# Hybrid decoder layer on 8 cores: the last stream entry in three parts, the last four down tiles in banks of their own, the copies by tokens among the up groups, 1 KB left unused behind each HBM row of the stream

## The chip, the cores and the metric

The kernel runs on the 8 cores of one Trainium2 chip. Each core computes 64 of the 512 tokens, and no core sends anything to another. A time is the device time of the slowest core in microseconds. A profiled execution gives, besides, a span for each core, from its first to its last instruction.

## What is computed

One decoder layer with `DEPTH` 1 on x of 512 tokens by 1024 channels, all in fp32, and a final norm:

```
mod = silu(c) @ w_mod + b_mod                      # 6 x 1024: shift, scale, gate, twice
h = modulate(rms_norm(x, g_mix), shift_m, scale_m)
q, k, v, u, vs, gate_a, gate_s = split(h @ w_in)
y_attn = moba_attention(q, k, v) @ w_attn_br
y_sgu = spatial_gating(gelu(u), gelu(vs), ...) @ w_sgu_br
merged = sigmoid(gate_a) * y_attn + sigmoid(gate_s) * y_sgu
x = x + gate_m * (merged @ w_out)
h = modulate(rms_norm(x, g_ffn), shift_f, scale_f)
act, lin = split(causal_dwconv(h @ w_up, w_conv, b_conv))     # 2 x 2816
x = x + gate_f * ((silu(act) * lin) @ w_down)
return rms_norm(x, g_final)
```

The change lies in how the weights come from HBM and in the last three lines.

## The kernel before

**The stream.** All weights lie in HBM as one tensor `stream` of 83 entries. An entry is 1 MB: 128 rows (one for each SBUF partition) of 8 KB, row behind row without a gap. It holds two tiles of 128x1024 fp32. SyncE (`sp`) issues the entries in order, `load` (L250 to L254), each as one DMA into a slot of `ring`, which has 16 slots; from the 17th entry on it first waits until both tiles that lay in the slot have been used (`tile_done`, counted by TensorE, and `mod_used`, counted by VectorE). The two tiles of an entry can be weights for TensorE or rows of `w_mod`, which VectorE multiplies and sums itself (`sum_mods`, L423).

**Up and down.** The channel-mixing part runs in 11 groups `g` (`UP_GROUPS`). For a group TensorE multiplies four up tiles (`dense`, L620, 128 matmul records), ScalarE begins the convolution from the PSUM bank (`begin_conv`, L379), VectorE adds the two other taps (`add_taps`, L577), ScalarE applies silu (L385) and VectorE multiplies to `glu` (`gate_glu`, L586). On VectorE `add_taps(g)` stands ahead of `gate_glu(g - 1)`. Two groups behind (`BEHIND`), TensorE multiplies the group's two down tiles (`down`, L803): each tile of `glu` against 1024 columns, as two matmuls of 512 columns that write partitions 0 to 63 and 64 to 127 of `DOWN_BANK`. All 22 down tiles add up in that one bank, which then holds 64 tokens by 1024 channels as 128 rows of 512. The stream's last two entries, 81 and 82, hold the four down tiles of groups 9 and 10, which come after the last up group.

**What is spread over tokens.** The last steps work with tokens on partitions, so the residual x (`own`), the gate `gate_f` and the gain `g_final` have to be laid out by tokens too. GpSimd builds diagonals (`diagonal`, L302), TensorE multiplies them into the banks 3, 4 and 5 (`spread_own_and_gain` during groups 0 to 3, `spread_gate`, L795, during groups 6 to 9), and ScalarE copies the three banks to `own_tok`, `gate_tok` and `gain_tok` (L395), all three at the last up group, between two silus.

**The end.** When all tiles are done VectorE forms down times gate (L603, two halves of 256 columns), adds the residual (L606, two halves); ScalarE squares and sums the halves (L401); TensorE adds the sums of partition p and p + 64 (L829); ScalarE takes the root (L404), VectorE its reciprocal (L609) and then the product of x, 1/root and gain (L611, two halves); SyncE stores each half (L269).

## Time and profile before

| | us |
|---|---|
| time, median of 2 runs (287.09 and 287.23) | 287.16 |
| time of the profiled execution | 286.88 |
| span of its slowest core (core 1) | 284.1 |
| span of all cores, lowest to highest | 281.9 to 284.1 |
| TensorE busy, core 1 | 227.4 (80%) |
| VectorE busy | 124.7 (44%) |
| ScalarE busy | 60.4 (21%) |
| busy share of the DMA engines in 37 of 40 slices, in tenths | 9 |

A busy TensorE is not TensorE at its peak, since its records overlap. An fp32 matmul of the program stands as two records in the trace. `PE` is TensorE's matmul, `PEld` its weight load, `DVE` VectorE, `ACT` ScalarE, `POOL` GpSimd, `SP` SyncE. Idle time called "issue" has no release in the trace.

### The profile page before, as it was taken

What the parts mean: (1) busy time and instruction counts of PE and PEld (TensorE: products, weight loads), DVE (VectorE), ACT (ScalarE), POOL (GpSimd) and SP (SyncE); (2) the same over time, 40 slices, a digit from 0 to 9 for tenths busy, and PEclk for the clock granted to TensorE, in tenths of its full rate; (3) what the DMA queues carried; (4) which work ended last, traced back from release to release, by engine and by line L of the source; (5) the groups of instructions that cost most, each with busy time, mean ns of one, the idle gap of its engine ahead of it and who ended that gap; (6) DMA issues with size and microseconds to landing.
All of it is one profiled execution on the core that took longest, in us unless ns stands there. A gap on an engine that the chain in (4) does not pass through costs nothing.

```text
span 284.1 us, 7107 instructions; the slowest of 8 cores (281.9 to 284.1 us)
## 1 busy us (share of the span) xinstructions
PE 227.4 (80%) x3160; PEld 152.1 (54%) x3160; DVE 124.7 (44%) x327; ACT 60.4 (21%) x141; POOL 12.5 (4%) x28
## 2 busy tenths in 40 slices
PE   5226999999999996698867557475989989989981
PEld 1003444444454245587667557474877767767730
DVE  1799452549991424573641211314556222211233
ACT  2622111111212016123312011210412222222151
POOL 1200000000000000000051000000000500000000
PEclk9999999999999999979997999687788888888887
DMA  6999999999999999999999999999999999999921
GB/s 164 296 331 341 344 332 352 335 347 305 362 347 320 355 336 336 333 345 333 339 339 341 328 348 328 345 318 346 322 341 335 350 338 336 341 351 321 323 91 37
DMA packets 13219, 90.43 MB, mean 318 GB/s; under 512 B 1475, under 2 KB 1859, under 8 KB 2566
## 3 DMA queue, kind: packets, MB, share of 16 engines
q1 hardware_dynamic: 13190, 89.99, 93.9%
q8 instruction: 24, 0.39, 0.7%
q14 instruction: 5, 0.04, 0.1%
HBM read 89.73 MB, written 0.26 MB: 317 GB/s over the span
## 4 chain that ended last, share of the span: by engine, by line
PE 77%; issue 12%; DVE 4%; DMA 4%; SPq 1%; ACT 1%; DVEq 0%
PE bank L620 34%; PE bank L658 11%; PE bank L662 10%; PE bank L803 9%; DMA ring<-stream 4%; PE bank L681 3%; PE bank L682 3%; PE bank L690 1%; DVE rstd L455 1%; PE bank L705 1%; PE bank L638 1%; DVE ring L423 1%; PE bank L717 1%; PE bank L790 1%; PE bank L777 1%
## 5 line engine op out<-in xcount | busy, mean ns | idle before, releaser
L620 PE MATMUL bank<-h,ring 128*64 128x66 f32 x2176 | 85.1, 240 | 19.5 <-issue 16.3
L620 PEld LDWEIGHTS bank<-h,ring 128*64 128x64 f32 x2176 | 79.9, 153 | 28.7 <-issue 28.4
L423 DVE CUSTOM_DVE_ANT_0 ring<-ring,c_act 128x1024 f32<-128x1024 f32 x48 | 56.7, 1219 | 28.8 <-DMA ring<-stream 28.8
L577 DVE SCALAR_TENSOR_TENSOR conv<-bank,cols,conv 128x64 f32<-128x64 f32 x88 | 18.9, 278 | 60.3 <-ACT conv L379 59.9
L658 PE MATMUL bank<-h,ring 128*128 128x512 f32 x64 | 31.7, 642 | 6.2 <-ACT h L321 6.2
L379 ACT ACTIVATE conv<-bank,cols 128x64 f32<-128x64 f32 x44 | 14.2, 403 | 71.4 <-PE bank L620 71.4
L662 PE MATMUL bank<-ring,h 128*128 128x512 f32 x64 | 28.8, 592 | 0.0
L803 PE MATMUL bank<-ring,glu 128*64 128x512 f32 x88 | 26.4, 700 | 1.2 <-issue 1.2
L658 PEld LDWEIGHTS bank<-h,ring 128*128 128x128 f32 x64 | 13.1, 207 | 24.3 <-issue 24.3
L662 PEld LDWEIGHTS bank<-ring,h 128*128 128x128 f32 x64 | 12.2, 190 | 15.4 <-issue 15.4
L321 ACT ACTIVATE h<-h,mod,gain 128x512 f32<-128x512 f32 x8 | 6.5, 813 | 43.1 <-DVE h L458 43.1
L803 PEld LDWEIGHTS bank<-ring,glu 128*64 128x64 f32 x88 | 8.9, 157 | 9.7 <-issue 9.6
L620 PE MATMUL bank<-merged,ring 128*64 128x66 f32 x256 | 8.5, 222 | 5.8 <-issue 5.3
L620 PEld LDWEIGHTS bank<-merged,ring 128*64 128x64 f32 x256 | 8.0, 137 | 6.3 <-issue 5.6
L302 POOL TENSOR_SCALAR kT<-ident,cols 128x128 f32<-128x128 f32 x8 | 4.7, 603 | 130.9 <-DVE gain L433 130.9
L502 DVE CUSTOM_DVE_ANT_0 probs<-bank,mask 66x512 f32<-66x512 f32 x8 | 5.2, 683 | 11.1 <-PE bank L638 11.1
L681 PE MATMUL bank<-ring,h 128*128 128x512 f32 x16 | 9.0, 644 | 0.0
L682 PE MATMUL bank<-ring,h 128*64 128x512 f32 x16 | 8.6, 618 | 0.0
L620 PE MATMUL bank<-u,ring 128*64 128x66 f32 x128 | 6.2, 254 | 2.3 <-issue 2.3
L344 ACT COPY probsT<-bank 128x264 f32<-128x264 f32 x8 | 2.6, 382 | 25.4 <-PE bank L638 25.4
L302 POOL TENSOR_SCALAR kT<-ident,mod 128x128 f32<-128x128 f32 x8 | 4.7, 603 | 69.5 <-DVE mod L429 69.5
L549 DVE SCALAR_TENSOR_TENSOR own<-bank,mod,own 128x66 f32<-128x66 f32 x8 | 2.3, 285 | 11.2 <-PE bank L620 11.2
(118 smaller groups left out, 174.9 us busy)
## 6 DMA issues: line engine op xcount, KB each, us to landing
ring<-stream SPq DMA_DIRECT2D x83, 1024.0 KB, 32.6
h<-xT SPq DMA_DIRECT2D x4, 512.0 KB, 7.4
spatial<-w_near SPq DMA_DIRECT2D x1, 297.0 KB, 32.2
out<-v SPq DMA_DIRECT2D x2, 128.0 KB, 1.8
spatial<-w_far SPq DMA_DIRECT2D x1, 148.5 KB, 29.6
cols<-columns SPq DMA_DIRECT2D x1, 127.0 KB, 9.0
c_act<-c SPq DMA_DIRECT2D x1, 4.0 KB
few<-few_in SPq DMA_DIRECT2D x1, 6.1 KB
```

What stands on the lines that cost most here:

```text
L302: pool.tensor_scalar(diagonal[:, of * KC + c], ident[:], source[:, at + c:at + c + 1], None, ALU.mult) \
L321: act.activation(h[:, k], h[:, k], ACT.Identity, scale=gain[:, 0, k:k + 1], bias=mod[:, SHIFT_M + k:SHIFT_M + k + 1]).then_inc(h_ready, 1)
L379: act.activation(conv[:, g % 3, j], turned(UP_BANKS[g % 4])[:, j, HALO:], ACT.Identity, scale=cols[:, C_WCONV + 2 * 2 * FC + at:C_WCONV + ...
L423: dve.tensor_tensor_reduce(w, w, c_act[:], 1.0, 0.0, ALU.mult, ALU.add, mod_sum[:, MODS[i]:MODS[i] + 1]) \
L502: dve.tensor_tensor_reduce(probs[:, e], bank[e][:ROWS], mask[:], -1.0, -MASKED, ALU.add, ALU.min, small[:ROWS, 8 + e:9 + e]).then_inc(scor ...
L577: ins = dve.scalar_tensor_tensor(out=conv[:, g % 3, j], in0=turned(UP_BANKS[g % 4])[:, j, tap:tap + OWN], scalar=cols[:, at:at + 1], in1=c ...
L620: ins = pe.matmul(to[at], w[:, at], moving, start=first, stop=last)
L658: ins = pe.matmul(bank[c][:], w[:, c * P:(c + 1) * P], h[:, k], start=k == 0, stop=k == KC - 1)
L662: ins = pe.matmul(bank[4 + n][:], h[:, k, n * P:(n + 1) * P], w[:, N:], start=k == 0, stop=k == KC - 1)
L681: pe.matmul(bank[4][:], h[:, k, :P], w, start=k == 0, stop=k == KC - 1)
L682: ins = pe.matmul(bank[5][:LATER], h[:, k, P:WINDOW], w, start=k == 0, stop=k == KC - 1)
L803: ins = pe.matmul(bank[DOWN_BANK][OWN * e:OWN * (e + 1)], glu[:, f], tile_at(t)[:, e * N:(e + 1) * N], start=f == 0, stop=f == FC - 1)
```

## The change

Four things, each visible in the diff.

1. **1 KB behind each row.** The host pads each 8 KB row of `stream` by `GAP` = 256 floats. The entries that are loaded are still 8 KB for each partition, but rows now begin 9 KB apart in HBM. Nothing of the padding is read.
2. **The last entry in three DMAs.** Tile 116 whole (4 KB a row), then the two halves of tile 117 (2 KB a row each), with a semaphore for each. The columns of the last four down tiles are laid out on the host so that a half of a tile holds output columns n*256 to n*256 + 255 of both partition halves.
3. **The last four down tiles in own banks.** `DOWN_BANK` now takes 18 tiles. The last four write banks 4 and 5 (`LAST_BANKS`), free again once the gate and the gain have been copied: bank 4 the first 256 columns of each partition half, bank 5 the second, each matmul 256 columns wide. VectorE multiplies and adds the sum of the first 18 tiles ahead of them (`summed_but_last`), and takes what the last four gave half by half (`last_done`). The gain is multiplied in (`scaled`) while the root is being found, and after the reciprocal VectorE scales half 0 while ScalarE scales half 1.
4. **The copies among the up groups.** `spread_gate` runs during groups 5 to 8 and the three copies of ScalarE stand in groups 5, 6 and 9.

The diff, cut to its core:

```diff
@@
 SLOTS = 16
+GAP = 256
@@
 DOWN_BANK, OWN_BANK, GATE_BANK, GAIN_BANK = 2, 3, 4, 5
+LAST = 2
+LAST_BANKS = (GATE_BANK, GAIN_BANK)
+HALVES = [slice(n * N // 2, (n + 1) * N // 2) for n in range(2)]
@@
         own_tok, gate_tok, gain_tok, final = (v[:, n] for n in range(4))
+        scaled = kT[:, 0]
@@
         landed = [sem(f"landed{n}") for n in range(SLOTS)]
+        last_landed = [sem(f"last_landed{n}") for n in range(3)]
@@
         spread_saved = sem("spread_saved")
-        out_ready = sem("out_ready")
+        summed_but_last = sem("summed_but_last")
+        last_done = sem("last_done")
+        rstd_ready = sem("rstd_ready")
+        out_ready = [sem(f"out_ready{n}") for n in range(2)]
@@
                         sp.wait_ge(mod_used if of == "mod" else tile_done, m + 1)
-                sp.dma_start(ring[:, entry % SLOTS], stream[entry]).then_inc(landed[entry % SLOTS], 16)
+                slot = entry % SLOTS
+                if entry < len(STREAM) // PAIR - 1:
+                    sp.dma_start(ring[:, slot], stream[entry, :, :PAIR * TILE]).then_inc(landed[slot], 16)
+                else:
+                    for n, part in enumerate((slice(0, TILE), slice(TILE, TILE + N), slice(TILE + N, 2 * TILE))):
+                        sp.dma_start(ring[:, slot, part], stream[entry, :, part]).then_inc(last_landed[n], 16)
@@
             for n in range(2):
-                part = slice(n * N // 2, (n + 1) * N // 2)
-                sp.wait_ge(out_ready, n + 1)
-                sp.dma_start(out[:, part], final[:, part]).then_inc(out_landed, 16)
+                sp.wait_ge(out_ready[n], 1)
+                sp.dma_start(out[:, HALVES[n]], final[:, HALVES[n]]).then_inc(out_landed, 16)
@@
                     silu(g - 1)
-                if g == UP_GROUPS - 1:
-                    act.wait_ge(spread_done, KC)
-                    for to, b in ((own_tok, OWN_BANK), (gate_tok, GATE_BANK), (gain_tok, GAIN_BANK)):
+                for at, spread, to, b in ((5, KC, own_tok, OWN_BANK), (6, KC, gain_tok, GAIN_BANK), (9, 2 * KC, gate_tok, GATE_BANK)):
+                    if g == at:
+                        act.wait_ge(spread_done, spread)
...
             load_root()
-            for n in range(2):
-                half = slice(n * N // 2, (n + 1) * N // 2)
+            for n, half in enumerate(HALVES):
...
                 .then_inc(own_root_ready, 1)
+            act.wait_ge(rstd_ready, 1)
+            act.activation(final[:, HALVES[1]], scaled[:, HALVES[1]], ACT.Copy, scale=small[:, 15:16]).then_inc(out_ready[1], 1)
@@
                         add_bias(GATE_F, KC).then_inc(mod_ready, 1)
-            wait_tiles(dve, TILES)
+            wait_tiles(dve, DOWN_AT[-LAST])
             dve.wait_ge(spread_saved, 3)
-            halves = [slice(n * N // 2, (n + 1) * N // 2) for n in range(2)]
-            for half in halves:
-                ins = dve.tensor_tensor(final[:, half], bank[DOWN_BANK][:, half], gate_tok[:, half], ALU.mult)
+            then(dve.tensor_tensor(final, bank[DOWN_BANK][:], gate_tok, ALU.mult))
+            dve.tensor_tensor(own_tok, own_tok, final, ALU.add).then_inc(summed_but_last, 1)
+            dve.wait_ge(summed_but_last, 1)
+            for n, half in enumerate(HALVES):
+                dve.wait_ge(last_done, n + 1)
+                then(dve.tensor_tensor(final[:, half], bank[LAST_BANKS[n]][:, :N // 2], gate_tok[:, half], ALU.mult))
+                dve.tensor_tensor(final[:, half], final[:, half], own_tok[:, half], ALU.add).then_inc(down_in, 1)
+            for n, half in enumerate(HALVES):
+                dve.wait_ge(down_in, n + 1)
+                ins = dve.tensor_tensor(scaled[:, half], final[:, half], gain_tok[:, half], ALU.mult)
             then(ins)
-            for half in halves:
-                dve.tensor_tensor(final[:, half], final[:, half], own_tok[:, half], ALU.add).then_inc(down_in, 1)
-            dve.wait_ge(down_in, 2)
             dve.wait_ge(own_root_ready, 2)
-            then(dve.reciprocal(small[:, 15:16], small[:, 14:15]))
-            for half in halves:
-                dve.scalar_tensor_tensor(out=final[:, half], in0=final[:, half], scalar=small[:, 15:16], in1=gain_tok[:, half],
-                                         op0=ALU.mult, op1=ALU.mult).then_inc(out_ready, 1)
+            dve.reciprocal(small[:, 15:16], small[:, 14:15]).then_inc(rstd_ready, 1)
+            dve.wait_ge(rstd_ready, 1)
+            dve.tensor_scalar(final[:, HALVES[0]], scaled[:, HALVES[0]], small[:, 15:16], None, ALU.mult).then_inc(out_ready[0], 1)
@@
                 pe.matmul(by_tokens(OWN_BANK, c), own[:, c, HALO:], ident[:], start=True, stop=True)
-                pe.matmul(by_tokens(GAIN_BANK, c), ones[:, :OWN], diagonal[:, c], start=True, stop=True)
+                pe.matmul(by_tokens(GAIN_BANK, c), ones[:, :OWN], diagonal[:, c], start=True, stop=True).then_inc(spread_done, 1)
@@
                         ins = pe.matmul(bank[DOWN_BANK][OWN * e:OWN * (e + 1)], glu[:, f], tile_at(t)[:, e * N:(e + 1) * N],
-                                        start=f == 0, stop=f == FC - 1)
+                                        start=f == 0, stop=f == FC - 2 * LAST - 1)
@@
                         spread_own_and_gain(c)
-                    elif g >= 6 and c - 12 < KC:
-                        spread_gate(c - 12)
-            for g in range(UP_GROUPS - BEHIND, UP_GROUPS):
+                    elif g >= 5 and c - 10 < KC:
+                        spread_gate(c - 10)
+            for g in range(UP_GROUPS - BEHIND, UP_GROUPS - LAST):
                 down(g)
+            pe.wait_ge(spread_saved, 3)
+            for f in range(FC - 2 * LAST, FC):
+                t = DOWN_AT[f // 2] + f % 2
+                pe.wait_ge(glu_ready, f // 2 + 1)
+                if t < TILES - 2:
+                    wait_landed(pe, ("tile", t))
+                elif t == TILES - 2:
+                    pe.wait_ge(last_landed[0], 16)
+                for n in range(2):
+                    if t == TILES - 1:
+                        pe.wait_ge(last_landed[1 + n], 16)
+                    for e in range(2):
+                        at = n * N + e * (N // 2)
+                        ins = pe.matmul(bank[LAST_BANKS[n]][OWN * e:OWN * (e + 1), :N // 2], glu[:, f],
+                                        tile_at(t)[:, at:at + N // 2], start=f == FC - 2 * LAST, stop=f == FC - 1)
+                    if t == TILES - 1:
+                        ins.then_inc(last_done, 1)
+                if t < TILES - 1:
+                    ins.then_inc(tile_done, 1)
             pe.wait_ge(pair_built, 2)
-            pe.wait_ge(spread_saved, 1)
@@
         tiles[DOWN_AT[g]:DOWN_AT[g] + 2] = a("w_down")[0].reshape(FC, P, TILE)[2 * g:2 * (g + 1)]
+    last = tiles[DOWN_AT[-LAST]:].reshape(2 * LAST, P, 2, 2, N // 2)
+    tiles[DOWN_AT[-LAST]:] = last.transpose(0, 1, 3, 2, 4).reshape(2 * LAST, P, TILE)
...
         "c": a("c"),
-        "stream": np.stack([w_modT[MODS[n]] if kind == "mod" else tiles[n] for kind, n in STREAM])
-                    .reshape(-1, PAIR, P, TILE).transpose(0, 2, 1, 3).reshape(-1, P, PAIR * TILE),
+        "stream": np.pad(np.stack([w_modT[MODS[n]] if kind == "mod" else tiles[n] for kind, n in STREAM])
+                         .reshape(-1, PAIR, P, TILE).transpose(0, 2, 1, 3).reshape(-1, P, PAIR * TILE),
+                         ((0, 0), (0, 0), (0, GAP))),
```

On TensorE, at the end of the program before: the last four down tiles, of which the last two lie in entry 82 (`landed2`).

```order
L803 MATMUL bank2<-ring,glu 64x512 [waits landed1,glu_ready]
L803 MATMUL bank2<-ring,glu 64x512
L803 MATMUL bank2<-ring,glu 64x512 [waits landed1]
L803 MATMUL bank2<-ring,glu 64x512
L803 MATMUL bank2<-ring,glu 64x512 [waits landed2,glu_ready]
L803 MATMUL bank2<-ring,glu 64x512
L803 MATMUL bank2<-ring,glu 64x512 [waits landed2]
L803 MATMUL bank2<-ring,glu 64x512
```

The same place of the changed kernel, from the second of the four tiles on.

```order
L859 MATMUL bank4<-ring,glu 64x256 [waits landed1,glu_ready]
L859 MATMUL bank4<-ring,glu 64x256
L859 MATMUL bank5<-ring,glu 64x256 x2
L859 MATMUL bank4<-ring,glu 64x256 [waits last_landed0,glu_ready]
L859 MATMUL bank4<-ring,glu 64x256
L859 MATMUL bank5<-ring,glu 64x256 x2
L859 MATMUL bank4<-ring,glu 64x256 [waits last_landed1,glu_ready]
L859 MATMUL bank4<-ring,glu 64x256
L859 MATMUL bank5<-ring,glu 64x256 [waits last_landed2]
```

Each matmul has become two of half the width, and the last tile's two halves wait for a DMA each. On VectorE, the rows from the last `glu` to the end, before (`v` holds `final`, `own_tok`, `gate_tok` and `gain_tok`):

```order
L603 TENSOR_TENSOR v<-bank2,v 128x256 [waits spread_saved,tile_done]
L603 TENSOR_TENSOR v<-bank2,v 128x256
L606 TENSOR_TENSOR v<-v 128x256 [waits dve_order]
L606 TENSOR_TENSOR v<-v 128x256
L609 RECIPROCAL small<-small 128x1 [waits own_root_ready,down_in]
L611 SCALAR_TENSOR_TENSOR v<-v,small 128x256 [waits dve_order]
L611 SCALAR_TENSOR_TENSOR v<-v,small 128x256
```

And now (`kT` holds `scaled`):

```order
L619 TENSOR_TENSOR v<-bank2,v 128x512 [waits spread_saved,tile_done]
L620 TENSOR_TENSOR v<-v 128x512 [waits dve_order]
L624 TENSOR_TENSOR v<-bank4,v 128x256 [waits last_done,summed_but_last]
L625 TENSOR_TENSOR v<-v 128x256 [waits dve_order]
L624 TENSOR_TENSOR v<-bank5,v 128x256 [waits last_done]
L625 TENSOR_TENSOR v<-v 128x256 [waits dve_order]
L628 TENSOR_TENSOR kT<-v 128x256 [waits down_in] x2
L631 RECIPROCAL small<-small 128x1 [waits own_root_ready,dve_order]
L633 TENSOR_SCALAR v<-kT,small 128x256 [waits rstd_ready]
```

Two operations of 512 columns have moved ahead of the last tiles, the product with the gain has moved ahead of the reciprocal, and one half of the last product has left for ScalarE.

## Rows read from the trace of the kernel before

**Rows 1.** the page's second part, core 1: GB/s moved in 40 equal slices

```profile
GB/s 164 296 331 341 344 332 352 335 347 305 362 347 320 355 336 336 333 345 333 339 339 341 328 348 328 345 318 346 322 341 335 350 338 336 341 351 321 323 91 37
```

**Rows 2.** the page's third and sixth parts: bytes; issues, KB each, us to landing

```profile
HBM read 89.73 MB, written 0.26 MB: 317 GB/s over the span
...
ring<-stream SPq DMA_DIRECT2D x83, 1024.0 KB, 32.6
...
out<-v SPq DMA_DIRECT2D x2, 128.0 KB, 1.8
```

**Rows 3.** table of windows, core 1: window, length, engines' busy us, PE clock, DMA share, GB/s

```profile
3.00:10.00 7.00, 3.68 (x4) 1.06 (x4) 3.25 (x5) 1.26 (x2) 0.00 (x0) 1.00 0.98 264
15.00:60.00 45.00, 38.50 (x81) 16.50 (x82) 27.12 (x58) 6.73 (x9) 0.00 (x0) 1.00 1.00 341
...
180.00:220.00 40.00, 31.68 (x641) 28.42 (x643) 18.28 (x59) 8.60 (x24) 0.30 (x1) 0.77 1.00 334
```

**Rows 4.** the same table for two shorter windows

```profile
63.00:72.00 9.00, 9.00 (x22) 3.98 (x21) 7.38 (x15) 0.82 (x1) 0.00 (x0) 1.00 0.97 320
72.00:90.00 18.00, 18.00 (x162) 9.17 (x160) 14.50 (x26) 4.40 (x7) 0.00 (x0) 1.00 1.00 343
```

**Rows 5.** view of the cores: span and mean granted TensorE clock

```profile
core 1: 284.1 us, clock 0.911
...
core 6: 284.0 us, clock 0.887
```

**Rows 6.** core 6, chain that ended last, window 262 to 285: start us, us, what

```profile
233.46 33.52 DMA ring<-stream
...
272.56 0.21 DVE glu L586
...
272.82 2.33 PE bank L803 x8
...
275.24 2.34 PE bank L803 x8
...
277.60 0.77 DVE v L603 x2
...
280.84 0.48 DVE v L611
```

**Rows 7.** core 6, timeline, 276 to 285: start us, us, engine line op out<-in

```profile
278.39 0.76 DVE L606 TENSOR_TENSOR v<-v 128x256 f32<-128x256 f32 x2
...
279.27 0.40 ACT L401 ACTIVATE vs_squares<-v 128x256 f32<-128x256 f32 x1
...
280.28 0.26 ACT L404 ACTIVATE small<-bank,eps 128x1 f32<-128x1 f32 x1 [0.52 <-PE bank L829]
280.64 0.16 DVE L609 RECIPROCAL small<-small 128x1 f32<-128x1 f32 x1 [1.49 <-ACT small L404]
...
281.35 0.82 SPq L269 DMA_DIRECT2D out<-v  x2
```

**Rows 8.** table of windows, core 6, where the stream ends

```profile
272.00:274.00 2.00, 1.85 (x10) 0.46 (x8) 1.05 (x5) 1.80 (x3) 0.00 (x0) 0.81 0.10 41
274.00:275.00 1.00, 1.00 (x6) 0.08 (x2) 0.00 (x0) 0.41 (x2) 0.00 (x0) 0.81 0.04 16
```

**Rows 9.** core 1, timeline: the down matmuls of the last four tiles and before

```profile
272.06 0.28 DVE L586 TENSOR_TENSOR glu<-conv 128x128 f32<-128x128 f32 x1
...
272.25 5.41 PE L803 MATMUL bank<-ring,glu 128*64 128x512 f32 x18 [1.18 <-issue]
```

**Rows 10.** core 1, timeline of GpSimd: the diagonals of the gate

```profile
219.70 4.66 POOL L302 TENSOR_SCALAR kT<-ident,mod 128x128 f32<-128x128 f32 x8 [69.55 <-DVE mod L429]
```

**Rows 11.** groups by form, core 1: count, busy us, mean ns, idle before

```profile
L385 ACT ACTIVATE conv<-conv 128x128 f32<-128x128 f32 x11 | 3.5, 316 | 0.2 <-DVE conv L577 0.2
...
L395 ACT COPY v<-bank 128x512 f32<-128x512 f32 x3 | 1.6, 611 | 0.0
...
L492 DVE TENSOR_SCALAR vs<-vs,small 128x512 f32<-128x512 f32 x1 | 0.5, 487 | 0.0
```

## The prediction

> **What bounds the kernel now.** I read the page's second and third parts first. From the third of 40 slices to the 38th the DMA engines move between 305 and 364 GB/s and never pause [rows 1], and the 89.7 MB that the core reads come almost all from 83 entries of 1 MB, which take 32.6 us from issue to landing [rows 2]. An entry is issued some ten entries before it is needed, so the queue is never empty. The windows say the same: 341, 334 and 343 GB/s with a DMA share of 1.00, whether TensorE runs at 2.4 GHz (granted 1.00) or mostly at 0.81 (0.77 on average in the third window), [rows 3, 4]. So up to about 272 us nothing that an engine does sets the time. The stream does: 83 entries are 87.0 MB, which at 338 GB/s (about the mean of the long windows) are 257 us, and 1% of rate is 2.6 us.
>
> Behind the stream lies a tail that depends on the engines. The chain on core 6, whose span is within 0.1 us of the slowest [rows 5], shows it: an entry's DMA, the last `glu`, two down tiles from 272.82 to 275.15, two more from 275.24 to 277.58, and then VectorE's first product at 277.60 [rows 6]. The gap at 275.2 is the wait for entry 82: in the window 274 to 275 the DMA engines still move 16 GB/s, and nothing behind it [rows 8]. From 277.6 to 281.3 one short operation follows another, and two stores end the kernel [rows 6, 7].
>
> So the change has two unlike parts: three edits that shorten the tail, and a pitch of 9 KB that touches the 257 us of stream.
>
> **The tail, TensorE's end.** I write T for the end of the last down matmul, 277.58 on core 6. Two tiles take 2.33 us alone, which includes the last record's run out [rows 6]. Four in a row therefore cost at most 4.67 us. Two tiles are eight records, four for each partition half; if 0.2 of the 2.33 is the run out they follow every 0.53 us, and four tiles cost 8 x 0.53 = 4.2 at the least. I take 4.4. The same columns pass through TensorE as before, since halving a matmul's width doubles the count. Before, tile 116 could begin only when all of entry 82 had landed, at 275.24. Now it needs a DMA of 512 KB that is queued ahead of the last 512 KB. On core 6 the four tiles begin with the `glu` at 272.82 and would end at 277.2 if no landing held them; what waits for the last landing (about 275.2) is half a tile, 0.53 us. So TensorE's own work is now the bound of this stretch and T moves by only 0.3 to 0.4 us. On core 1 the four tiles begin at 272.25 and end at 277.66 [rows 9]; with 4.4 us from the `glu` at 272.34 they end at 276.75, 0.9 us sooner. Core 6 was level with core 1 and gains less, so it counts: 0.35 us.
>
> **The tail, VectorE and ScalarE.** Before, on core 6: VectorE's four operations from 277.60 to 279.15 (T + 1.57), ScalarE's second square at 279.27, the root at 280.28, the reciprocal done at 280.80, the first product begun at 280.84 and 0.48 us long, the stores' issue 281.35 to 282.17 [rows 6, 7]. Now half 0 is finished by TensorE 0.53 us before T. VectorE's product takes 0.44 until its result may be read (278.39 less 277.60, less the 0.35 step of the pair) and its sum 0.35 before the next may start, so half 1's product starts at T + 0.3 and its sum ends near T + 1.16, 0.41 sooner. ScalarE's second square no longer queues behind the first, 0.1 more. The root and the reciprocal are the same work, so the reciprocal is done at T + 2.7 instead of T + 3.22. Then a `tensor_scalar` of 256 columns replaces a 0.48 us product; its nearest row is 0.487 us for 512 columns [rows 11], so about 0.25. ScalarE's half runs beside it. First store at T + 3.0, second behind it by SyncE's 0.41 (0.82 for two): issue done at T + 3.82 instead of T + 4.59. That is 0.77 us.
>
> **What costs nothing if its cover holds.** The two operations of 512 columns (together about 1.5 us, by twice the 0.76 us pair of halves) stand behind the last `glu` at 273.2 and are done by 274.8; VectorE is not wanted before T - 0.5, so 2 us are left; without that cover they would cost their 1.5. ScalarE's copies, 0.611 us each, ended before the last silu, and silu waited 0.2 us for the convolution, not for them [rows 11]; taking them out gains nothing there, and in groups 5, 6 and 9 ScalarE mostly waits for TensorE. The gate's spreading moves up to group 5; its diagonals are made from 219.70 on, eight in 4.66 us [rows 10], two are wanted in group 5, and the first two exist at 220.9. Where TensorE is then no row here says; were it early it would stand still for a few us at the most, with some ten entries queued for the DMA, and nothing would come later. SyncE issues two more DMAs some 30 us before they land. Their rows of 2 and 4 KB may move a little slower than 8 KB rows: nothing to 0.3 us, the ends being no loss and one store's share of the 1.8 us that small rows take to land [rows 2]; I take 0.1.
>
> Sum of the tail: 0.35 + 0.77 - 0.1 = 1.0 us on the core that then ends last; with the bounds 0.6 to 1.8.
>
> **The pitch.** No row shows a 9 KB pitch. Bounded from above: the best slices are 364, 362 and 355 GB/s [rows 1], but each stands beside a poor one; 352, the next below, is 4% over 338 and would give 10 us. From below: the stretch with 2.4 KB and 6 KB transfers between the entries moved 320 GB/s against 343 behind it [rows 4], and the x loads with 4 KB rows at the start 264 [rows 3]. So the rate is not blind to what is asked of HBM. But rows stay 8 KB, and the nearest rows are those of the stream itself: 341, 334, 343, which is 338 less 1.2% and plus 1.5%. I take their middle, +0.2% or 0.5 us, and keep -1.2% to +4% for the range.
>
> The loads' rate per core can be set beside a page. The Trainium skill (HBM Reference, Specifications) gives about 358 GB/s for a core when both of a pair stream, and the trace's 338 stays 6% under it; by that page alone an untroubled stream would be 14 us shorter. The skill (DMA: Bandwidth & Descriptors, Latency and other measured facts) says that large power-of-two row pitches alias and should be padded by a few KiB or the tiles laid out contiguously; this stream was contiguous already, so by that rule the padding would give nothing, and no row here shows either pitch beside the other.
>
> **Rivals.**
> A, the forecast (0.45): the rate stays between -0.4% and +1%. The profiled run, 286.9, less 1.0 of tail and 0.5 of stream is 285.4; the median of before stood 0.3 over its profiled run, so 285.7. Own range 283.6 to 287.2.
> B, the pitch breaks up collisions (0.37): 16 engines each walk rows that begin 8 KB apart, and every slice between 305 and 364 is what is left after stalls; rows that begin 1 KB later each time spread them. For it: the mean is 4% under a slice of 352, without a stretch to explain it. Against it: the long windows differ by less than 3% whatever the engines do, as they would if HBM simply gave no more. With +1 to +4%, 2.6 to 10 us more, so 275.5 to 283; at its middle 279.5. Faster by 2% (281.4) needs 4.3 us of stream, +1.7%; most of B lies beyond.
> C, slower (0.13): rows no longer lie end to end, each 8 KB row begins off its old boundary, and HBM serves each a bit worse. For it: 320 and 264 GB/s where other shapes were loaded. Price: -1.2% costs 3.1 us, 289; from -0.4% on the tail's gain is gone, from -2.6% it is slower by 2%. Against it: a gap of 1 KB changes no transfer's size.
> D, the tail does nothing (0.05): the last DMAs of 512 and 256 KB land later than the 1 MB did, by a microsecond, since three DMAs end where one did. Then 286.7.
>
> **Numbers.** The likeliest is A: 285.7 us. Two per cent, 5.7 us, is about what a measurement of this kernel can tell from no change. The range reaches into B down to 276.5 and into C up to 288.5. Faster by over 2%: B's larger part, 0.29. Slower by over 2%: C's far end, 0.05. The rest 0.66.
>
> **What would show it.** The pitch: GB/s in the windows 15 to 60 and 180 to 220, 338 under A, above 342 under B, below 335 under C, and the time at which the DMA engines fall silent, 275 now. TensorE: L859 from the `glu` to T in 4.4 us without a gap, T at 277.2 on core 6. VectorE: the two 512-column operations done before T - 1, the second square at about T + 1.2, the stores' issue done at T + 3.8. If L859 has a gap ahead of its last half tile, the landing still bounds; if the 512-column rows end after T - 0.5, the cover was gone. The forecast is wrong above all if the stream's rate moves, since 1% of it is worth more than the whole tail.

## The result and the profile after

| | before | after |
|---|---|---|
| time, median | 287.2 us | 285.4 us |
| time of the profiled execution | 286.9 | 286.0 |
| span of its slowest core | 284.1 (core 1) | 284.3 (core 7) |
| what the time holds beyond that span, profiled execution | 2.8 | 1.7 |
| TensorE's matmul records, slowest core | 3160 | 3176 |

The ratio of the times is 0.9934, with a 95% interval of 0.9913 to 0.9955: the kernel is 0.7% faster, about 1.9 us, within the 2% that the forecast had as its likeliest case, and the median lies 0.3 us under the forecast 285.7. The table already says that the number did not come about as forecast. In the profiled pair the slowest core's span did not become shorter; all of that pair's gain lies outside the spans.

In some executions the cores of one die run at a lower granted clock and the time is some per cent longer; all means here leave these out. Means over many executions part the gain more surely. The spans of the kernel before are on record from its 33 executions beside the first experiments (mean time 287.29); beside after only its times are (mean 287.2). From these 33 to the 18 of after, the longest of the eight spans fell from 284.7 to 283.6 (1.1 us, with a standard error of 0.25), the mean of the eight spans from 283.23 to 281.97 (1.26 us, standard error 0.1), and the time less the longest span from 2.59 to 1.72 (0.87 us, standard error 0.05). 1.1 and 0.87 are the 2.0 us between the mean times, 287.29 and 285.28.

**The stream.** The page of after (core 7), with its slices and its issues, answers to [rows 1, 2]:

```profile
GB/s 163 304 327 347 341 337 347 347 340 314 357 329 310 355 346 335 338 340 340 337 340 342 342 340 310 330 343 340 339 341 337 338 348 338 343 332 332 307 91 39
...
q8 instruction: 25, 0.41, 0.6%
...
ring<-stream SPq DMA_DIRECT2D x82, 1024.0 KB, 33.2
...
ring<-stream SPq DMA_DIRECT2D x1, 512.0 KB, 33.2
ring<-stream SPq DMA_DIRECT2D x2, 256.0 KB, 30.0
```

The slices still lie near 340, and an entry still takes 33 us from issue to landing. The last entry is now three issues. The table of windows, core 7, answers to [rows 3]:

```profile
15.00:60.00 45.00, 38.42 (x82) 16.60 (x83) 26.94 (x57) 6.50 (x9) 0.08 (x1) 1.00 1.00 342
120.00:180.00 60.00, 45.55 (x1042) 41.25 (x1042) 22.96 (x67) 12.41 (x37) 4.66 (x8) 0.90 0.99 336
180.00:220.00 40.00, 35.44 (x724) 30.38 (x722) 18.71 (x61) 8.64 (x25) 4.66 (x8) 0.80 0.99 340
```

342 stands where 341 stood, and 340 where 334 stood on another core. On the mean of all eight cores the windows 15 to 60, 120 to 180 and 180 to 240 us have 341, 337 and 336 GB/s before and 343, 336 and 339 after. The stream has, within 1%, the rate that it had.

**The tail.** The view of the cores answers to [rows 5], and the chain that ended last, core 7, to [rows 6] (start, us, what):

```profile
core 0: 281.2 us, clock 0.872
...
core 5: 283.7 us, clock 0.874
...
core 7: 284.3 us, clock 0.900
```

```profile
236.10 34.36 DMA ring<-stream
...
270.60 3.61 PE bank L824 x8
274.20 3.69 PE bank L859 x28
...
277.99 0.43 DVE v L624
...
280.72 0.27 ACT small L420
```

Core 7 ends last because TensorE was late on it: the down tiles of group 8 start at 270.60 and take 3.61 us, where the pair of tiles took 2.33 before. The table of windows for that core says why (columns as in [rows 3]):

```profile
270.00:272.00 2.00, 1.40 (x4) 0.58 (x6) 1.41 (x7) 0.99 (x2) 0.00 (x0) 0.58 0.71 258
272.00:274.00 2.00, 2.00 (x6) 0.53 (x4) 0.00 (x0) 0.81 (x2) 0.00 (x0) 0.51 0.17 66
274.00:276.00 2.00, 2.00 (x18) 1.40 (x16) 1.39 (x2) 0.00 (x0) 0.00 (x0) 0.81 0.03 12
```

TensorE had stood idle for 2.8 us ahead of 270.60, and its granted clock is then 0.51 to 0.58, the lower of its two levels (1.2 GHz), until about 274. On core 5 the clock is 0.50 from 272.8 to 276.2, after 1.7 us of idle time, and the last four tiles themselves are slow. Those two cores end at 283.7 and 284.3, the other six between 281.2 and 282.6. Before, the eight stood between 281.9 and 284.1; one of them, core 4, had 0.50 too, from 268.7 to 272.1, ahead of its last four tiles, and ended at 282.3.

Core 3 is the nearest measure of what the low clock cost core 7. Its entry 80 and its last part land within 0.11 us of core 7's (270.36 and 275.36 against 270.46 and 275.47) and its clock is 1.00. Its last four tiles begin at 272.98 and end at 276.65, those of core 7 begin at 274.01 and end at 278.40, 1.75 us later.

TensorE's last four tiles on three cores of after (timeline: start, us, what, idle before and its releaser), with the `glu` of group 9 on core 0, the answer to [rows 9]:

```profile
core 0 of [0, 1, 2, 3, 4, 5, 6, 7], span 281.2 us
...
269.47 0.28 DVE L604 TENSOR_TENSOR glu<-conv 128x128 f32<-128x128 f32 x1
...
270.93 4.30 PE L859 MATMUL bank<-ring,glu 128*64 128x256 f32 x32 [0.97 <-DMA ring<-stream]
core 3 of [0, 1, 2, 3, 4, 5, 6, 7], span 282.6 us
...
272.98 3.67 PE L859 MATMUL bank<-ring,glu 128*64 128x256 f32 x32 [0.40 <-DMA ring<-stream]
core 5 of [0, 1, 2, 3, 4, 5, 6, 7], span 283.7 us
...
271.91 5.75 PE L859 MATMUL bank<-ring,glu 128*64 128x256 f32 x32 [1.72 <-DMA ring<-stream]
```

On core 0 the four tiles take 4.30 us, at a granted clock of 0.81 that rises to 1.00 at 274.5; on cores 4 and 6, at 0.81 throughout, they take 4.43, at 1.00 (core 3) 3.67, and at 0.81 and 0.50 in turn (core 5) 5.75, all without a gap. What released them is in all three rows the landing of entry 81 (`ring<-stream`). It is not the `glu`: the first two of the four tiles need that of group 9, which on core 0 was ready at 269.75, and the last two that of group 10, ready at 270.2. On core 7, VectorE and what follows, the answer to [rows 7]:

```profile
274.24 0.69 DVE L619 TENSOR_TENSOR v<-bank,v 128x512 f32<-128x512 f32 x1 [2.61 <-PE bank L824]
274.97 0.69 DVE L620 TENSOR_TENSOR v<-v 128x512 f32<-128x512 f32 x1
277.99 0.42 DVE L624 TENSOR_TENSOR v<-bank,v 128x256 f32<-128x256 f32 x1 [2.33 <-PE bank L859]
...
281.08 0.16 DVE L631 RECIPROCAL small<-small 128x1 f32<-128x1 f32 x1 [0.75 <-ACT small L420]
...
281.28 0.35 DVE L633 TENSOR_SCALAR v<-kT,small 128x256 f32<-128x256 f32 x1
281.66 0.82 SPq L285 DMA_DIRECT2D out<-v  x2
```

The two operations of 512 columns (L619, L620) are done 2.3 us ahead of L624. The reciprocal is at 281.08, the last product 0.35 us, SyncE's two issues 0.82 as before.

### The profile page after: what moved, and what is told of

Read it like the earlier page. It is cut to its first block, busy times and chain, and to the rows that moved or that the text cites. A ratio compares the mean times of both kernels' runs of the same rounds, so it can differ in the third digit from the quotient of the medians.

```text
span 284.3 us, 7148 instructions; the slowest of 8 cores (281.2 to 284.3 us)
## 1 busy us (share of the span) xinstructions
PE 229.0 (81%) x3176; PEld 152.2 (54%) x3176; DVE 126.2 (44%) x330; ACT 61.0 (21%) x142; POOL 13.0 (5%) x28
## 4 chain that ended last, share of the span: by engine, by line
PE 57%; DMA 28%; issue 7%; DVE 4%; SPq 1%; ACT 1%; DVEq 0%
DMA ring<-stream 28%; PE bank L641 21%; PE bank L679 11%; PE bank L683 10%; PE bank L702 3%; PE bank L703 3%; PE bank L824 2%; PE bank L711 1%; PE bank L859 1%; DVE rstd L473 1%; PE bank L726 1%; PE bank L659 1%; PE bank L798 1%; DVE ring L441 1%; PE bank L738 1%
## 5 line engine op out<-in xcount | busy, mean ns | idle before, releaser
L641 PE MATMUL bank<-h,ring 128*64 128x66 f32 x2176 | 83.9, 241 | 16.4 <-issue 7.2
L641 PEld LDWEIGHTS bank<-h,ring 128*64 128x64 f32 x2176 | 78.7, 154 | 25.7 <-issue 19.9
L679 PE MATMUL bank<-h,ring 128*128 128x512 f32 x64 | 31.1, 632 | 6.6 <-ACT h L337 6.6
L824 PE MATMUL bank<-ring,glu 128*64 128x512 f32 x72 | 22.3, 743 | 6.3 <-DMA ring<-stream 6.3
L824 PEld LDWEIGHTS bank<-ring,glu 128*64 128x64 f32 x72 | 6.4, 161 | 13.2 <-issue 13.2
L641 PE MATMUL bank<-attn,ring 128*64 128x66 f32 x128 | 4.3, 222 | 2.9 <-issue 2.9
```

The lines of the kernel that those rows point to most:

```text
L641: ins = pe.matmul(to[at], w[:, at], moving, start=first, stop=last)
L679: ins = pe.matmul(bank[c][:], w[:, c * P:(c + 1) * P], h[:, k], start=k == 0, stop=k == KC - 1)
L824: ins = pe.matmul(bank[DOWN_BANK][OWN * e:OWN * (e + 1)], glu[:, f], tile_at(t)[:, e * N:(e + 1) * N], start=f == 0, stop=f == FC - 2 * LA ...
```

## The experiments

"Mean span" is the mean over the eight cores and a kernel's executions, with a standard error of some 0.1 us (0.15 in the group of pe_tail); the ratio is that to the kernel before on the same chip.

| kernel | time | mean span | time less longest span | ratio (95%) |
|---|---|---|---|---|
| before, beside after | 287.2 | not on record | | |
| after | 285.3 | 282.0 | 1.7 | 0.9934 (0.9913 to 0.9955) |
| before, beside the next four | 287.3 | 283.2 | 2.6 | |
| pitch_only | 286.9 | 283.1 | 2.6 | 0.9986 (0.9960 to 1.0012) |
| no_pitch | 285.2 | 281.9 | 1.7 | 0.9928 (0.9899 to 0.9956) |
| one_part | 285.7 | 282.6 | 1.7 | 0.9943 (0.9915 to 0.9972) |
| finish_only | 287.1 | 283.15 | 2.7 | 0.9982 (0.9952 to 1.0013) |
| before, beside the next four | 287.2 | 283.2 | 2.5 | |
| banks_only | 286.0 | 282.8 | 1.7 | 0.9971 (0.9944 to 0.9997) |
| copies_only | 287.0 | 283.1 | 2.6 | 0.9995 (0.9971 to 1.0018) |
| pe_longer | 288.3 | 284.6 | 1.7 | 1.0053 (1.0034 to 1.0072) |
| split_four | 284.8 | 282.0 | 1.7 | 0.9932 (0.9912 to 0.9953) |
| before, beside the next three | 290.5 | 284.5 | 2.5 | |
| pe_tail | 289.0 | 284.5 | 1.8 | 0.9950 (0.9908 to 0.9993) |
| pitch_1mb | 391.0 | 387.2 | 1.7 | 1.346 (1.335 to 1.357) |
| warm | 290.6 | 284.3 | 1.7 | 1.0007 (0.9965 to 1.0049) |
| before, beside the last | 292.2 | 287.8 | 2.6 | |
| split_81 | 290.2 | 286.4 | 1.7 | 0.9934 (0.9905 to 0.9963) |

The chip differs from group to group (the kernel before takes 287.2 to 292.2 us), so a kernel is set against the one of before in its own group. Only the mean span of after has to be set against that of another group, the first with spans, whose kernel before takes 287.3 us.

### The pitch: pitch_only, no_pitch, pitch_1mb

pitch_only is the kernel before with the padding and nothing else; no_pitch is the kernel after with

```diff
-GAP = 256
+GAP = 0
```

> The kernel before with the 1 KB behind each HBM row and nothing else. If the tail made the whole gain and the pitch nearly nothing (my theory), this stays at 287.2 less 0 to 0.5 us, ratio 0.998 to 1.000, and the DMA rate in 15 to 60 and 180 to 220 us stays within 1% of 341 and 334. If the pitch is what helped (rival), it is faster by at least 1 us, ratio 0.9965 or below, and the last entry lands about 1 us or more sooner than the 273.2 to 275.1 us of the cores before. If the pitch costs (rival C), it is above 287.5.

> The changed kernel without the 1 KB behind each row (rows end to end again), the other three edits kept. Tail theory: 285.4 to 286.0 us, ratio 0.993 to 0.997 to the kernel before. Pitch theory: 286.5 to 287, ratio above 0.997. If the pitch cost time, it is under 285.0.

pitch_only's mean span is 0.1 us under that of before, no_pitch's 0.1 us under that of after. The windows of no_pitch (core 3) show the stream without the gap:

```profile
15.00:60.00 45.00, 38.58 (x83) 16.63 (x84) 27.06 (x58) 6.79 (x9) 0.27 (x1) 1.00 1.00 342
...
120.00:180.00 60.00, 46.14 (x1033) 42.30 (x1034) 21.68 (x62) 11.40 (x33) 4.66 (x8) 0.84 0.99 337
```

342 and 337 stand against after's 342 and 336. On the mean of the eight cores no_pitch has 342, 336 and 338 GB/s in the windows 15 to 60, 120 to 180 and 180 to 240, as after has within 1, and pitch_only 341, 337 and 336, as before has. Moving the row starts from 8 to 9 KB apart is worth 0.1 us or nothing; the two halves of this pair have opposite signs. So the stream was not held by collisions that such a gap removes, and both rival B (a gain of 1% or more) and rival C (a loss of 0.4% or more) fall.

To see whether HBM is blind to the pitch altogether, pitch_1mb lays each partition's rows 1 MB apart: the same 8 KB rows, the same entries.

```diff
-    sp.dma_start(ring[:, slot], stream[entry, :, :PAIR * TILE])
+    sp.dma_start(ring[:, slot], stream[:, entry * PAIR * TILE:(entry + 1) * PAIR * TILE])
```

> The changed kernel with the stream laid out the other way round: each of 128 rows holds its 8 KB of all entries one behind the other, so that the rows of one load lie 1 MB apart; loads of 8 KB rows as before. If HBM's rate for these 8 KB reads does not depend on where rows begin (as pitch_only and no_pitch suggest for 8 and 9 KB), the rate stays at 337 to 343 GB/s and the time at 285.3. If a large power of two as pitch makes rows collide, the rate falls well below, to 200 GB/s for the stated case of the Trainium skill's DMA page, and the time exceeds 400 us.

```profile
15.00:60.00 45.00, 36.83 (x69) 15.35 (x70) 20.29 (x41) 4.75 (x6) 0.20 (x1) 0.92 0.99 242
...
180.00:240.00 60.00, 38.20 (x815) 36.58 (x812) 12.81 (x41) 8.03 (x23) 4.66 (x8) 0.79 0.97 238
```

It moves 238 to 242 GB/s and takes 391 us. So the rate does depend on where rows begin, though it falls less than the second theory had it (200 GB/s and over 400 us). The share of busy DMA engines is nearly as high as before (0.97 to 0.99), so each row takes longer; it is not that fewer are asked for. The Trainium skill (DMA: Bandwidth & Descriptors, Latency and other measured facts) says that large power-of-two row pitches alias: the trace agrees for 1 MB, with 338 falling to 240 GB/s (the page's own figures, for copies of other tiles, are 207 GB/s at a pitch of 512 KiB and 164 at 2 MiB). For 8 KB, where rows lie end to end, the runs show nothing to be padded away.

### The last entry in three parts: one_part, split_four, split_81

one_part is after with the last entry as one DMA; TensorE waits for it once (`wait_landed(pe, ("tile", t))`).

> The changed kernel with its last entry in one DMA of 1 MB again, so that tiles 116 and 117 both wait for all of it. My prediction had TensorE's own work as the bound from the last glu on: then T (end of the last down matmul) comes 0.3 to 0.6 us later, since two tiles (2.1 us) are left behind the last landing and only one and a half are so now, and the time is 285.4 + 0.3 to 0.6. Rival: the landing bounds, and the parts are worth the whole time of one and a half tiles, 1.5 us: 286.9. Second rival: three DMAs end later than one, the parts cost as much as they give: 285.4 or less.

Its mean span is 0.63 us longer than after's, its time 0.4 us, as the first theory had it. Its one DMA lands at 274.3 us in the mean of the cores, where the last of after's three does too, so the second rival falls. The last four tiles show the gap again, here on core 2 at a granted clock of 0.81:

```profile
271.29 2.33 PE L849 MATMUL bank<-ring,glu 128*64 128x256 f32 x16 [1.13 <-DMA ring<-stream]
274.17 2.33 PE L849 MATMUL bank<-ring,glu 128*64 128x256 f32 x16 [0.55 <-DMA ring<-stream]
```

TensorE stands for 0.55 us between the second and the third tile. From the last landing (by the trace's landings) to T it takes 2.08 us at a clock of 1.00 and 2.46 at 0.81, the whole of two tiles. In after it is 1.3 us at 1.00 (cores 2 and 3) and 2.0 to 2.1 at 0.81 (cores 0, 4 and 6; on the other three TensorE was late or its clock at 0.50, and it is 2.65 to 3.4). The parts land 1.26, 0.59 and 0.63 us behind each other (core 0: 270.79 for entry 81, then 272.05, 272.64, 273.27), so on core 0 the first part is there 1.1 us after the four tiles began, well before the third tile's turn; there only TensorE's own 4.30 us count, as forecast. At 1.00 it is no different: on core 2 the last part lands at 274.27, and the matmuls that need it begin at 274.98.

Before, T came two tiles behind the landing of entry 82 on seven of the eight cores (2.07 us at 1.00, 2.46 to 2.52 at 0.81; core 1 was late by itself). In after it comes four tiles behind the landing of entry 81: on six of the eight cores the four tiles begin 0.13 to 0.14 us after it. That landing is therefore the next to split. split_four splits entries 78 to 81 by tiles too; split_81 only entry 81, without the gap of 1 KB. In both, `load` issues

```diff
+                if entry in second_landed:
+                    sp.dma_start(ring[:, slot, :TILE], stream[entry, :, :TILE]).then_inc(landed[slot], 16)
+                    sp.dma_start(ring[:, slot, TILE:], stream[entry, :, TILE:PAIR * TILE]).then_inc(second_landed[entry], 16)
```

> The changed kernel with entries 78 to 81 too in two DMAs each, one for each tile, with a semaphore of its own. If TensorE still ends late because tiles 114 and 115 both wait for all of entry 81 (it begins them 0.14 us after that landing in most cores), each tile now comes about 1.25 us sooner (the spacing of the last entry's first part behind entry 81 is 1.25 us), and at the clock of 0.81, where T follows the last landing by 2.0 us and not 1.3, T comes up to 0.7 us sooner. Time 284.8 to 285.3 against 285.3. If the last landing alone bounds, no change on cores at full clock (1.3 us stays) and the time is 285.3; if more and smaller DMAs end later, it is above 285.6.

> The changed kernel without the 1 KB behind each row and with entry 81 too in two DMAs, one for each tile. split_four brought T to 0.8 to 1.75 us behind the last landing (1.3 to 3.4 in the changed kernel), but its last landing came at 274.8 in the mean of the cores, 0.6 later than in the changed kernel, and its mean span stayed at 282.0. If the later landing came from the eight smaller DMAs, two of them keep it at 274.3 and T gains about 0.4: mean span 281.6, time 284.9. If what one gains the other loses here too, mean span is 281.9 to 282.0 and the time that of no_pitch, 285.2.

In split_four TensorE starts each tile as it lands (core 0):

```profile
270.63 1.08 PE L866 MATMUL bank<-ring,glu 128*64 128x256 f32 x8 [0.27 <-DMA ring<-stream]
...
273.52 1.95 PE L866 MATMUL bank<-ring,glu 128*64 128x256 f32 x16 [0.41 <-DMA ring<-stream]
```

T comes only 0.8 to 1.75 us behind the last landing. But in this execution that landing is at 274.8 on the mean of the cores, against 274.3 in after, and the mean span over all executions is 282.0, as after's. That the smaller DMAs made the landing later is not shown: in the profiled executions of the kernels that load these entries as before it lies anywhere from 274.1 (banks_only) to 275.0 (finish_only). split_81 gains 1.4 us of mean span over its own before, against after's 1.26 and no_pitch's 1.32: with a standard error of some 0.17 that is no difference, and its ratio is after's to the fourth place. Why neither split shows in the mean span what TensorE saves stays open. No version ran clearly faster than after.

### The own banks and the finish: banks_only, finish_only, copies_only

banks_only is one_part without the gap and without the new finish: the last four tiles in banks 4 and 5 and the sum of the others ahead, but the reciprocal and `scalar_tensor_tensor` of before behind them. finish_only is before with the new finish alone: the product with the gain ahead of the reciprocal, and half 1 on ScalarE. copies_only is before with the copies and the spreading moved.

```diff
+                for at, spread, to, b in ((5, KC, own_tok, OWN_BANK), (6, KC, gain_tok, GAIN_BANK), (9, 2 * KC, gate_tok, GATE_BANK)):
+                    if g == at:
+                        act.wait_ge(spread_done, spread)
```

> The changed kernel with only two of its edits: the last four tiles in own banks with VectorE's sum ahead of them, and the copies among the up groups. One DMA for the last entry, no pitch, the old last products. Before and after differ by 1.26 us in mean span. If the halves from own banks carry what one_part had (mean span 282.6, end of the last matmul to the end of the span 0.48 shorter), the mean span is 282.7 here (0.1 of the 0.48 belonged to the last products, by finish_only), time less span is 1.7 us, time 285.8 to 286.1. If the last products carried it, mean span is 283.1.

> The kernel before with only the end of the chain changed: the gain is multiplied in while the root is found, and after the reciprocal VectorE scales one half and ScalarE the other. From the end of the last down matmul to the end of the kernel the trace of before has 6.03 to 6.07 us and that of the change 5.51. If the last products carry that gain it is 0.25 us here (first store issued 0.25 sooner); if the halves that TensorE now finishes one by one carry it, it is nothing. Time 286.9 to 287.2; a change of under 0.1% would not be told from none by the times, the rows decide.

> The kernel before with only the gate's spreading one group earlier and ScalarE's three copies in groups 5, 6 and 9. My prediction: nothing, since the last silu waited for the convolution and not for the copies. Mean span 283.2, time less span 2.6 us, last silu begun within 0.2 us of the convolution's end as before. If the copies had held silu back, the last glu comes sooner after the last up tile by as much.

Each against the kernel before of its own group, banks_only gains 0.40 us of mean span (0.12), copies_only 0.09 (0.1) and finish_only 0.08 (0.14), with the standard errors in brackets. So only the gain of banks_only is clear of noise. ScalarE in copies_only, core 0, before the end:

```profile
267.96 0.32 ACT L385 ACTIVATE conv<-conv 128x128 f32<-128x128 f32 x1
269.90 0.31 ACT L385 ACTIVATE conv<-conv 128x128 f32<-128x128 f32 x1 [1.62 <-DVE conv L577]
```

The copies are gone from between the two silus, and the second still waits, 1.62 us, for VectorE's convolution: the copies had not held it back. The new finish of finish_only, core 0 (which shows `final` by `v` and `scaled` by `kT`):

```profile
278.98 0.75 DVE L613 TENSOR_TENSOR kT<-v 128x256 f32<-128x256 f32 x2
...
280.55 0.16 DVE L616 RECIPROCAL small<-small 128x1 f32<-128x1 f32 x1 [0.82 <-ACT small L406]
280.75 0.51 ACT L409 ACTIVATE v<-kT,small 128x256 f32<-128x256 f32 x1 [0.30 <-DVE small L616]
280.75 0.35 DVE L618 TENSOR_SCALAR v<-kT,small 128x256 f32<-128x256 f32 x1
281.13 0.82 SPq L271 DMA_DIRECT2D out<-v  x2
```

From 280.55, the reciprocal, to the stores' issue at 281.13 are 0.58 us; before it is 0.71 on core 0. The product with the gain, 0.75 us, lies under ScalarE's work. The first store's issue comes 3.74 to 3.79 us behind T before, 3.60 to 3.67 in finish_only (3.82 on one core), 3.39 to 3.55 in banks_only and 3.25 to 3.40 in after. So the new finish gives 0.13 us, half of the 0.25 expected of it, and the halves in own banks with the sum ahead 0.3. T to the end of the span is 6.3 to 6.5 us before, 6.2 to 6.3 in finish_only (6.6 on one core), 6.0 to 6.2 in banks_only, 5.9 to 6.0 in after.

### The time outside the spans: pe_longer, pe_tail

The table above shows a step that no theory of mine had named: the time less the longest span is 2.5 to 2.7 us in before, pitch_only, finish_only and copies_only, and 1.7 in each kernel that has the last four tiles in halves. What these share is 8 more matmuls on TensorE, 16 more in the count of records (3176 against 3160). The view of the DMA queues, core 0, window 276 to 288 in 40 slices of 0.3 us, before and then after, shows what else differs:

```profile
core 0 of [0, 1, 2, 3, 4, 5, 6, 7], span 283.5 us
...
GB/s 0 0 0 0 0 0 0 0 0 0 0 0 0 0 0 0 0 0 0 307 219 331 17 0 0 0 0 0 0 0 0 55 0 0 0 0 0 0 0 0
...
q8 instruction: 1, 0.02, 0.6%
```

```profile
core 0 of [0, 1, 2, 3, 4, 5, 6, 7], span 281.2 us
...
GB/s 0 0 0 0 55 0 0 0 0 0 0 215 246 331 82 0 0 0 0 0 0 0 0 0 0 0 0 0 0 0 0 0 0 0 0 0 0 0 0 0
```

The block at 215 to 331 GB/s is the two stores. The small one at 55 GB/s is a packet of 16 KB on the queue of the instructions. Before, it moves at 285.4, which is 1.9 us after core 0's last instruction (span 283.5); after, at 277.4, within the span. The pages count 24 such packets within the span before and 25 after.

The theory was then that TensorE's program reaches its next packet earlier if it is longer, so that the last one is not fetched after the end. pe_longer adds nine matmuls of one column to before, ahead of everything, and pe_tail eight behind the last down tile (and behind all three of ScalarE's copies, since they write the gate's bank); their results are not read. pe_tail's are

```diff
+            for _ in range(8):
+                pe.matmul(bank[GATE_BANK][:OWN, :1], ones[:, :OWN], ones[:, :1], start=True, stop=True)
```

> The kernel before with nine matmuls of one column more on TensorE, at its very start, where it waits for the first load; nothing else. Reason: the mean of time less longest span is 2.6 us in the kernel before, in pitch_only and in finish_only, and 1.7 us in the changed kernel, no_pitch and one_part; and the last 16 KB packet of the instruction queue comes at 285.4 us, behind the span, in the first three and at 277 to 279, inside it, in the other three. TensorE has 6320 recorded matmuls and weight loads before and 6352 after, and 16 KB are 256 instructions of 64 bytes, so a boundary (25 x 256 = 6400 with the unrecorded ones) may have been crossed. If the length of TensorE's program is the cause, this kernel's last instruction packet comes inside the span, its time less span falls to 1.7 us, its mean span stays at 283.2, and its time is 0.9 us below before, ratio 0.997. Rival: the early end of the down bank or the copies shorten what lies outside the span in another way; then 2.6 us stays and the time is that of before.

> The kernel before with eight matmuls of one column (16 records, as many as the change adds) behind its last down tile, where TensorE waits 1.94 us for ScalarE's squares; nothing else. pe_longer took time less span from 2.6 to 1.7 us, but its nine matmuls at the start moved every later instruction, and its mean span rose 1.4 us, with a stall of 2.5 us in the last up group. If that rise came only from where TensorE's program was lengthened, this kernel keeps the mean span of before within 0.3 us (up to 0.6 more if the last barrier now waits for the packet) and has 1.7 us less span: time 0.3 to 0.9 below before, ratio 0.997 to 0.999. If lengthening the program costs as such, the span rises by 1 us or more again.

Both took the step: from 2.54 to 1.71 us and from 2.49 to 1.78, with standard errors under 0.1. The scatter goes with it: from execution to execution the term lies between 1.8 and 3.0 us in the kernels whose last packet comes behind the span, and between 1.67 and 1.85 in all others. In pe_tail (core 0, the same slices) the packet is at 279.9, inside the span of 283.0:

```profile
core 0 of [0, 1, 2, 3, 4, 5, 6, 7], span 283.0 us
...
GB/s 0 0 0 0 0 0 0 0 0 0 0 0 0 55 0 0 263 167 7 307 130 0 0 0 0 0 0 0 0 0 0 0 0 0 0 0 0 0 0 0
```

pe_tail's mean span is that of its before, 284.50 against 284.54, though its added matmuls take 1.04 us on TensorE beside VectorE's products. Its time is 1.4 us shorter (ratio 0.9908 to 0.9993) with more work: 0.71 us of that is the term outside the spans, and the rest, 0.7 us of the longest span, has a standard error of 0.6 and is not told from nothing. What is shown is that the count of TensorE's instructions sets the term, and that it moves together with the place of the last packet; that the late fetch itself is what the end waits for was argued from the times only. Inside the span the packet seems to have a price too. On the five cores of pe_tail where it moves beside the two stores (core 0: 279.9 to 280.9), T to the end of the span takes 6.7 to 7.4 us, and 6.7 to 7.3 in pe_longer, where it does so on all eight. On the other three cores of pe_tail, where it came 5 us or more ahead of the stores, it takes 6.4, as before.

The expectation of pe_longer was as wrong in its span as it was right outside it: 1.4 us longer, 0.5% slower. Core 6, the view of the DMA queues in the window 268.2 to 269.3, then the timeline:

```profile
q8 instruction: 1, 0.02, 5.0%
```

```profile
270.62 0.51 PE L620 MATMUL bank<-h,ring 128*64 128x66 f32 x10 [2.48 <-issue]
...
274.56 3.65 PE L805 MATMUL bank<-ring,glu 128*64 128x512 f32 x16 [1.66 <-DVE glu L586]
```

The last up group's matmuls stand for 2.48 us on "issue", and the last down tiles start at 274.56, behind the `glu` that they delayed. The packet moves from 268.3 to 269.2, within that stand (268.1 to 270.6). It is so on seven of the eight cores: stands of 1.0 to 2.9 us in the last up group, each of which ends 1.2 to 1.5 us after a packet of 16 KB has landed. Behind 255 us the kernel before has such stands on one core only, of 0.6 to 1.2 us. So TensorE waits there for its instructions, as far as the records tell. The nine matmuls moved the place in the program at which each packet is needed, and one now falls into the last up group, where the way to the end runs over TensorE.

### A warm clock: warm

The slowest cores of after had a granted clock of 0.50 in their last tiles or just ahead of them, each after TensorE had been idle. warm adds two matmuls of 512 columns, whose results are not read, one ahead of group 8's down tiles and one ahead of the last four.

```diff
+                if g == UP_GROUPS - 1:
+                    keep_busy(1)
```

> The changed kernel with two matmuls of 512 columns more whose result nobody reads, one ahead of the down tiles of group 8 and one ahead of the last four, where TensorE mostly waits for an entry (0.95 and 0.97 us on core 0, 2.77 us on core 7, whose granted clock then fell to 1.2 GHz for 3.4 us and whose last tiles took 3.6 us instead of 2.1). If those falls set the slowest core, fewer cores show 0.50 in 268 to 278, the longest span comes nearer the mean span (1.6 us above it now), and the time is 284.3 to 285.0. If the matmuls only come in the way (0.85 to 1.05 us each where the entry is already there), mean span rises by 0.3 to 1.0 and the time is 285.6 to 286.3.

The first expectation failed: the mean span is 0.28 us under that of before, where after's is 1.26 under, and the ratio is 1.0007. That is 1.0 us more of mean span than after has, at the upper end of what the second expectation had for matmuls that come in the way. Two cores still fell to 0.50 (core 5 from 268.6, core 3 from 275.4), as many as in after. The last four tiles take 3.67 us on seven cores, at 1.00, but in pe_tail, on the same chip and without the added matmuls, all cores are at 1.00 there too. And another thing has come between, here on core 6:

```profile
270.20 3.79 PE L641 MATMUL bank<-h,ring 128*64 128x66 f32 x121 [2.05 <-issue]
...
277.89 3.67 PE L866 MATMUL bank<-ring,glu 128*64 128x256 f32 x32
```

Again an "issue" of 2.05 us stands ahead of the last up group, and on this core T is 7.4 us behind the last landing. That the added matmuls did this by moving the packets is not shown: pe_tail, whose program is that of before up to its last tile, has stands of 1.8 us in up groups too (cores 1, 3 and 4), and T up to 5.0 us behind the last landing (core 6). So the experiment does not tell what the low clock costs. Cores 3 and 7 of after, 1.75 us apart, are the nearest measure of it, and one pair of cores in one execution is no more than that.

## Why the prediction was right, and where it was not

The number is 0.3 us from the median, and that is in part luck. In means, 1.5 us were forecast (0.5 of pitch, 1.0 of tail) and 2.0 came; the medians are 1.8 apart. The 0.5 of the pitch did not come, and 0.87 that the prediction did not know of came outside the spans.

- **What bounds the kernel.** Held. The rate of the stream is unchanged, the last landing is at 274.4 us before and 274.3 after on the mean of the cores, and the gain within the spans lies behind the landing of entry 81.
- **The pitch**, "+0.2% or 0.5 us". This step failed: it was worth 0.1 us or nothing, and its sign is not known. The middle of windows that differ for other reasons was taken for an effect of the gap. By the rule that the prediction cites from the Trainium skill (DMA: Bandwidth & Descriptors, Latency and other measured facts), to pad large pitches or to lay tiles out contiguously, a contiguous stream gets nothing; that was the better guide. Rival B (0.37) had too much of the chance: the long windows within 3% of each other, which the prediction itself held against it, said more than single slices. Its prices (275.5 to 283) also count from 285.7, which already holds the 0.5 us of pitch; without it each is 0.5 us higher.
- **TensorE's end**, 4.4 us from the `glu` to T without a gap. Held at a granted clock of 0.81 (4.43 us on cores 4 and 6), and so did TensorE as the bound behind the start. The start itself was off: on all eight cores entry 81 landed after the `glu` of group 9, on core 0 by 1.0 us, and on six it set the start. At 1.00 the four tiles take 3.67 and with a stretch at 0.50 5.75: the step took one clock for all cores. Its 0.35 us was for a core at 0.81; on the average it is more: the three parts alone are worth 0.63 us of mean span (2.46 less 2.0 us behind the last landing at 0.81, 2.08 less 1.3 at 1.00). Of core 1 the prediction misread its row: the 18 records from 272.25 on hold two of the pair before, the four tiles begin at 272.76, and there TensorE was late, not the landing; the 0.9 us for that core does not follow.
- **The finish**, "T + 3.0" for the first store and 0.77 us in all. This term was mis-sized. The first store is at T + 3.25 to T + 3.4, where it was at T + 3.74 to T + 3.79 before, and the gain is 0.48 us. Two terms were too small: half 0's product starts 0.4 us ahead of T (core 7) and not 0.53, and the `tensor_scalar` takes 0.35 us for 256 columns where 0.25 was taken from 0.487 for 512. So halving the columns took off 0.14 us, not half. By the first store's place in banks_only and finish_only, 0.3 of it comes from the halves with the sum formed ahead and 0.13 from the new product.
- **What costs nothing.** Held. The 512-column operations are done 2.3 us ahead of need (core 7: 275.66 against 277.99), and copies_only gained 0.1 us at most. The three smaller DMAs end when one_part's single one does (0.1 was taken as their cost), so rival D falls too.
- **The sum.** Within the mean span 1.26 us came, where the tail was forecast to give 1.0. In the longest span, which the forecast was for, it is 1.1. The spread from the mean to the slowest core, 1.46 us before and 1.59 after, has a standard error of 0.15 each and did not change beyond it.
- **What lies outside the spans.** The prediction carried it over unchanged. That is the missing step: the change makes TensorE's program 8 matmuls longer, and 0.87 us went with that. pe_tail shows it alone (0.71 us).

In parts of mean span: the three parts 0.63, own banks with the sum ahead and the copies 0.40, the new finish 0.1, the pitch 0.1 or nothing; together 1.1 to 1.2 of the 1.26, each with a standard error of about 0.1. To it come 0.87 us outside.

## What to carry to other kernels

Where the DMA engines are at a share of 1.00 and the transfers are already contiguous, look to the tail alone, and cost it for each level of the clock that the cores show. Set a forecast against the time and not only against the span: a few instructions more or less on the engine with the longest program can move what lies outside it by close to a microsecond, and where the program's packets are fetched is a thing to look at before the reasons for a stall are sought elsewhere. Splitting the last transfer pays until the engine that uses it is the bound; two further splits gained nothing clear of noise here.

## What the runs showed of the hardware

**Instructions are data on the same DMA engines.** The page counts 25 packets of 16 KB (0.41 MB) for 6352 records of TensorE, one for some 254. Beside the stream such a packet takes 0.9 to 2.2 us. In the last up group of pe_longer TensorE stands on "issue" for 1.0 to 2.9 us on seven of eight cores, until 1.2 to 1.5 us after a packet's landing. The Trainium skill (Runtime: NRT & Kernel Launch, Instruction fetch mechanics) states blocks of 16 KiB, 256 instructions, which the engine's sequencer fetches through a DMA queue of its own; the trace agrees. It calls the cost of crossing a block mostly hidden. In the kernel before that is so on seven of eight cores behind 255 us, where TensorE mostly waits for an entry anyway; in pe_longer's last up group, beside a stream with a DMA share of 1.00, it is not, and there the measurement decides.

**A program that is longer ended sooner.** Eight matmuls of one column, 1.04 us of TensorE's time, took the time outside the spans from 2.5 to 1.8 us and left the mean span as it was.

**The pitch works at 1 MB and not at 8 or 9 KB:** 238 to 242 GB/s (core 6, profiled) against 335 to 343 in the means over the cores.

**TensorE's clock in the tail.** After an idle stretch of 2.8 us on core 7 the granted clock was 0.5 for the 3.4 us that followed, and the pair of down tiles took 3.61 us where 2.33 stands at 0.81 and 2.04 to 2.09 at 1.00.
